# Retention group norm on ScalarE activations that sum as they go, and the state multiply on VectorE

**Profiler page.** How to read it: one execution, slowest core, us unless ns; L and a number is a source line. 1 busy time by engine, 2 the same in 40 slices (tenths; PEclk the granted TensorE clock), 3 DMA queues, 4 the chain that set the end, 5 groups by cost and what they waited for, 6 DMA issues and landing times.

```text
span 4761.1 us, 60424 instructions; the slowest of 8 cores (4708.7 to 4761.1 us)
## 1 busy us (share of the span) xinstructions
PE 3279.4 (69%) x17604; PEld 1575.0 (33%) x17604; DVE 2011.4 (42%) x4977; ACT 1261.5 (26%) x2276; POOL 1382.1 (29%) x1187
## 2 busy tenths in 40 slices
PE   0768585867868585777566667858586667768574
PEld 0334242333334242333223333324243333334231
DVE  1444435344454545353434354454534253444433
ACT  0223232312323232322222222323232222323221
POOL 0323142332313242333222232314232232314232
PEclk9979697878879697888778788979798788879797
DMA  4658375756758475767886756747485766658496
GB/s 75 112 86 137 77 114 112 111 103 109 120 96 137 85 112 115 111 109 120 150 120 122 105 99 109 124 93 118 95 120 119 111 111 110 116 99 141 87 141 121
DMA packets 457097, 529.44 MB, mean 111 GB/s; under 512 B 12296, under 2 KB 430728, under 8 KB 456776
## 3 DMA queue, kind: packets, MB, share of 16 engines
q0 software_dynamic: 412848, 405.99, 58.8%
q1 hardware_dynamic: 43928, 119.57, 7.4%
HBM read 894.78 MB, written 36.70 MB: 196 GB/s over the span
## 4 chain that ended last, share of the span: by engine, by line
PE 40%; DMA 22%; DVE 18%; issue 11%; POOL 5%; ACT 1%; DVEq 1%; POOLq 0%; ACTq 0%; SPq 0%
PE ps L536 35%; DMA ring<-w_in 18%; PE ps L511 2%; POOL uwt L890 2%; DVE f L677 1%; DMA ring<-w_out 1%; DVEq L127 1%; DVE f L936 1%; DVE small L498 1%; DVE h L615 1%; DVE f L853 1%; DVE small L842 1%; DVE small L840 1%; POOL accmx L940 1%; DMA Gscr<-Lt 1%
## 5 line engine op out<-in xcount | busy, mean ns | idle before, releaser
L536 PE MATMUL ps<-ring,hT 128*128 128x512 bf16 (+1 forms) x9152 | 2169.4, 396 | 397.0 <-DMA ring<-w_in 358.2
L536 PEld LDWEIGHTS ps<-ring,hT 128*128 128x128 bf16 x9152 | 914.7, 103 | 1518.2 <-issue 689.1
L361 POOL DMA_DIRECT2D ring<-w_in x306 | 277.0, 906 | 1090.5 <-PE ps L536 661.3
L511 PE MATMUL ps<-cmat,ybr 128*128 128x128 bf16 x816 | 99.9, 261 | 626.5 <-DVE ybr L907 362.8
L936 DVE SCALAR_TENSOR_TENSOR f<-tm,ps 128x512 f32<-128x512 bf16 x264 | 181.3, 688 | 663.7 <-PE ps L536 596.4
L923 ACT ACTIVATE tm<-ps 128x512 bf16<-128x512 f32 x396 | 233.0, 597 | 740.3 <-PE ps L536 740.3
L536 PE MATMUL ps<-ring,brT 128*128 128x512 bf16 x1584 | 420.0, 419 | 5.1 <-DMA ring<-w_branch 4.8
L511 PEld LDWEIGHTS ps<-cmat,ybr 128*128 128x128 bf16 x816 | 65.4, 113 | 735.4 <-issue 719.2
L519 ACT COPY brT<-ps 128x512 bf16<-128x512 bf16 x204 | 120.2, 590 | 667.3 <-PE ps L511 667.3
L361 POOL DMA_DIRECT2D ring<-w_branch x108 | 81.5, 754 | 709.8 <-PE ps L536 613.5
L677 DVE TENSOR_TENSOR f<-ps,biasT 128x512 f32<-128x512 f32 x264 | 162.2, 682 | 294.9 <-PE ps L669 294.9
(11 more groups left out here) (108 smaller groups left out, 3632.6 us busy)
## 6 DMA issues: line engine op xcount, KB each, us to landing
ring<-w_in POOLq DMA_DIRECT2D x288, 1024.0 KB, 11.4
ring<-w_branch POOLq DMA_DIRECT2D x108, 512.0 KB, 7.6
ring<-w_out POOLq DMA_DIRECT2D x36, 1024.0 KB, 10.2
xs<-xr SPq DMA_DIRECT2D x34, 512.0 KB, 3.1
xt<-xs SPq DMA_DIRECT2D x34, 512.0 KB, 5.9
xt<-x SPq DMA_DIRECT2D x32, 512.0 KB, 4.0
xr<-x SPq DMA_DIRECT2D x32, 512.0 KB, 4.5
xr<-xs SPq DMA_DIRECT2D x32, 512.0 KB, 4.9
```

Source lines behind the costliest of these rows:

```text
L361: S.add("pool", lambda e, src=src, nkc=nkc, ncols=ncols, slot=slot: e.dma_start(out=ring[slot].t[:, 0:nkc, 0:ncols], in_=src), writes=[rin ...
L511: ins = e.transpose(out=psb[:, k * 128:(k + 1) * 128], in_=ap, identity=ident)
L536: ins = e.matmul(ps.t[:, 0:ncols], lhsT=lhs_aps[kc], rhs=wt.t[:, kc, 0:ncols], start=(kc == 0), stop=(kc == nkc - 1))
```

**Timings so far.**

| what | value |
|---|---|
| time, median of 2 runs (lowest to highest) | 4847.36 us (4768.39 to 4926.33) |
| the profiled execution's own time; its span | 4762.63 us; 4761.1 us |
| TensorE busy, granted clock | 69%, 0.833 |
| VectorE, ScalarE, GpSimd busy | 42%, 26%, 29% |
| chain that ended last: TensorE, DMA, VectorE, GpSimd | 40%, 22%, 18%, 5% |
| state add on VectorE (L798), mean of one | 690 ns, x60 |
| state multiply on GpSimd (L800), mean of one | 1040 ns, x60 |

**Reference program.**

```python
def step(state, kv):
    return gamma_chunk * state + kv, state
_, prev_states = lax.scan(step, jnp.zeros_like(chunk_kv[0]), chunk_kv)
cross = jnp.einsum('bnihd,nbhde,hi->bnihe', qc, prev_states, xi)
o = (inner + cross).astype(jnp.float32)
mu = jnp.mean(o, axis=-1, keepdims=True)              # 4 heads of 128
var = jnp.mean(jnp.square(o - mu), axis=-1, keepdims=True)
o = (o - mu) * lax.rsqrt(var + GN_EPS)
# ... later: yr = o * silu(rg), then the branch projection
```

**Change tried.** Three things. The multiply of the retention state by its decay moves from GpSimd to VectorE. In the group norm, one copy and one square of 512 columns on ScalarE and two reductions on VectorE become four copies and four squares of 128 columns, each with a sum in `accum_out`. The subtraction and the multiplication of 512 columns on VectorE become one small VectorE instruction (minus mean times inverse deviation) and four ScalarE activations of 128 columns with scale and bias. An assertion on the schedule is also added; it makes no instruction.

```diff
-                    S.add("pool", lambda e, tz=tz: e.tensor_tensor(
+                    S.add("dve", lambda e, tz=tz: e.tensor_tensor(
                         out=Zst.t[:].rearrange("p (h c) -> p h c", h=4), in0=tz.t[:].rearrange("p (h c) -> p h c", h=4),
                         in1=g128b, op=ALU.mult), reads=[tz.b, cf.b], writes=[Zst.b])
...
-                S.add("act", lambda e, osb=osb, op_=op_: e.copy(out=osb.t[:], in_=op_.t[:, :]), reads=[op_.b], writes=[osb.b])
-                S.add("act", lambda e, osb=osb, sq=sq: e.activation(out=sq.t[:], in_=osb.t[:], func=AF.Square), reads=[osb.b], writes=[sq.b])
-                S.add("dve", lambda e, osb=osb, sm=sm: e.tensor_reduce(out=sm.t[:, 0:4], in_=osb.t[:].rearrange("p (h c) -> p h c", h=4),
-                                                                       axis=AX.X, op=ALU.add), reads=[osb.b], writes=[sm.b])
-                S.add("dve", lambda e, sq=sq, sm=sm: e.tensor_reduce(out=sm.t[:, 4:8], in_=sq.t[:].rearrange("p (h c) -> p h c", h=4),
-                                                                     axis=AX.X, op=ALU.add), reads=[sq.b], writes=[sm.b])
+                for hd in range(4):
+                    sl = slice(hd * 128, (hd + 1) * 128)
+                    S.add("act", lambda e, osb=osb, op_=op_, sm=sm, sl=sl, hd=hd: e.activation(
+                        out=osb.t[:, sl], in_=op_.t[:, sl], func=AF.Identity, accum_out=sm.t[:, hd:hd + 1]),
+                        reads=[op_.b], writes=[osb.b, sm.b])
+                for hd in range(4):
+                    sl = slice(hd * 128, (hd + 1) * 128)
+                    S.add("act", lambda e, osb=osb, sq=sq, sm=sm, sl=sl, hd=hd: e.activation(
+                        out=sq.t[:, sl], in_=osb.t[:, sl], func=AF.Square, accum_out=sm.t[:, 4 + hd:5 + hd]),
+                        reads=[osb.b], writes=[sq.b, sm.b])
...
                 rsqrt_small(sm.t[:, 12:16], sm.t[:, 4:8], tmp, 4, [sm.b])
-                S.add("dve", lambda e, osb=osb, sm=sm: e.tensor_tensor(
-                    out=osb.t[:].rearrange("p (h c) -> p h c", h=4), in0=osb.t[:].rearrange("p (h c) -> p h c", h=4),
-                    in1=sm.t[:, 0:4].unsqueeze(2).broadcast_to([128, 4, 128]), op=ALU.subtract), reads=[osb.b, sm.b], writes=[osb.b])
-                S.add("dve", lambda e, osb=osb, sm=sm: e.tensor_tensor(
-                    out=osb.t[:].rearrange("p (h c) -> p h c", h=4), in0=osb.t[:].rearrange("p (h c) -> p h c", h=4),
-                    in1=sm.t[:, 12:16].unsqueeze(2).broadcast_to([128, 4, 128]), op=ALU.mult), reads=[osb.b, sm.b], writes=[osb.b])
+                S.add("dve", lambda e, sm=sm: e.scalar_tensor_tensor(out=sm.t[:, 8:12], in0=sm.t[:, 0:4], scalar=-1.0, in1=sm.t[:, 12:16],
+                                                                     op0=ALU.mult, op1=ALU.mult), reads=[sm.b], writes=[sm.b])
+                for hd in range(4):
+                    sl = slice(hd * 128, (hd + 1) * 128)
+                    S.add("act", lambda e, osb=osb, sm=sm, sl=sl, hd=hd: e.activation(
+                        out=osb.t[:, sl], in_=osb.t[:, sl], func=AF.Identity, scale=sm.t[:, 12 + hd:13 + hd], bias=sm.t[:, 8 + hd:9 + hd]),
+                        reads=[osb.b, sm.b], writes=[osb.b])
```

More of the change, by code:

```diff
@@ L595, in load_x @@
             else:
+                assert xs_b[l - 1][gb].writers, "schedule error: layer input read before the previous layer stored it"
                 S.add("sp", lambda e: e.dma_start(out=dst.t[:], in_=xs_d[l - 1][s, n * 128:(n + 1) * 128, :]),
```

**Outcome.** Slower: a run takes 5.0% more time than it did.

The changed kernel is slower: ratio 1.0502 to the kernel before, 95% interval 1.0458 to 1.0547. Its median is 5041.97 us over 11 runs (4983.43 to 5198.74), beside 4771.59 us over 10 runs of before; the medians hold executions in which one die ran at a lower granted clock, and the ratio leaves those out. On the 4763 us of the profiled execution before, 1.0502 is 5002 us, +239 us (218 to 261 us by the interval). The profiled execution after took 4985.22 us, 222.6 us more than the one before.

A forecast was written before the change was run, and what follows sets the result against it. The prediction took the group norm's chain to bound the kernel, its blocks not overlapping in ScalarE's queue: +195 us, less 20 us or so for the state multiply, about +170 us on 4763 us, so 4930 us, 8 in 10 between 4850 and 5020.

The forecast's parts named there:

- That this stretch is on the path: In the group norm, first ScalarE copy to fourth gate multiply, 30.85 us: whatever lengthens it is added to the span.
- The size of a block: In the group norm: 10.3 us a block without overlap, 42.5 us for four and the last multiply, +195 us in all.
- The state multiply: Retention state's decay multiply, on VectorE about 0.69 us against 1.04 us on GpSimd, without handover: returns 20 us or so.
- The strongest way to no slowdown: In the norm, ScalarE overlaps reads and dependent starts: 0.28 us per activation, 7.9 us a block, 4770 us; within 2%: 0.14.

**Why the prediction was right in direction and short in size.**

**The main cause: ScalarE's queue makes the four blocks of a superblock follow one another.** The change put the normalizing activations, which need VectorE's statistics, on ScalarE ahead of the next block's statistics. ScalarE works in order, so it waits for VectorE in each block before it can begin the next. A block then takes 10.08 us (first copies at 2243.05 and 2253.13): 3.71 us of copies and squares with sums, 4.21 us in which ScalarE waits for VectorE's small chain, 2.16 us until the next block starts. Before, ScalarE ran ahead and VectorE set the pace at 6.77 us. From ScalarE's first copy of a superblock to GpSimd's last gate multiply a core spends, in all 18 superblocks, 521.6 us before and 718.5 us after, +196.9 us of the 239 us lost (5.02% of 4763 us). With the same instructions and the statistics of all blocks put first, this sum is 441.9 us and the time 0.994 of the kernel before (0.987 to 1.001): the work on ScalarE isn't the cost, its order is. With the normalization alone back on VectorE the ratio is 1.0024; with the statistics alone back there, and the normalization still waiting on ScalarE, it is 1.0324.

**That this stretch is on the path: right.** The prediction said that whatever lengthens the norm of a superblock is added to the span, since the gate multiplies stand ahead of the next weight load in GpSimd's queue. The stretch grew by 196.9 us, and the time from its end to the next attention scores stayed (1642.0 and 1641.8 us), so it was paid in full. One reading in it was wrong: it had TensorE wait 16.58 us for weights right behind the stretch. That is the load's own time on the chain; in the kernel before TensorE itself stood idle there for 5.87 us, worked, and stood idle again for 4.35 us. The predicted sum doesn't use this figure.

**The size of a block: right, by errors that cancel.** Predicted were 10.3 us, four blocks and the last multiply at 42.5 us, and +195 us in all; measured are 10.08 us, 42.0 us and +196.9 us; that the totals meet so closely is in part luck. The eight activations with sums were put at 0.51 us each, 4.1 us; they started 0.46 to 0.49 us apart and took 3.71 us. What is left of the 10.3 us for VectorE's chain and the handovers, 4.5 us, measured 4.21 us. The four normalizing ones were sized after a cast of that width, 0.276 us, and put at 1.7 us; they take 0.493 us each, 2.25 us in all, and the next block starts 2.16 us after the first of them. The superblocks of four grew by 11.6 us, as predicted, the two short ones by 5.9 us instead of 4.5. The squares of the same width, with a constant scale, took 0.309 us; what the normalizing ones have beyond that is a scale and a bias read from a tile, though no run varies this alone. The Trainium skill ("ScalarE: Activation LUTs", "What ACT_TABLE_LOAD costs") gives 186 ns + 0.833 ns a column, and about 93 ns more for each such operand; that makes 479 ns here, an estimate from that page, and this trace agrees (493 ns).

**The state multiply: wrong, and this is the step that failed.** The prediction let it return 20 us, since VectorE needs 0.69 us for what took GpSimd 1.04 us. The time from the first state add to the last masked score didn't move (198.1 and 198.3 us): three handovers got shorter, but the fourth multiply, which nobody on VectorE had waited for, now stands in VectorE's own queue. And the multiply had held GpSimd's queue, which the prediction left out. Without it the next weight load of 1 MB is issued 20.9 us earlier, while the next superblock's activations are being loaded, and these land in 5.8 us instead of 4.0 us (the loads of x; 7.6 instead of 5.9 us for those of xs). Moved alone in the kernel before, the multiply costs 0.99% (0.76 to 1.23%), 47 us, and VectorE's wait for the pre-norm (the RMS norm of the next superblock, which stands ahead of the state add in its queue) grows from 72.0 to 110.6 us; with a one-column copy on GpSimd that waits for the same state add, and the multiply still on VectorE, the ratio is 1.0003 and the wait 71.7 us. So the term is about -47 us where the prediction had +20, and that is the gap between the forecast of +170 us and the 239 us measured. In the changed kernel itself, to put the multiply back on GpSimd took the ratio from 1.0502 to 1.0425, some 37 us. The Trainium skill ("DMA: Bandwidth & Descriptors", "Rules for kernel authors") says that transfers issued from different engines run on the same 16 DMA engines and interleave; the landing times of this trace agree (5.8 against 4.0 us, with the weights issued by GpSimd and the activations by SyncE).

**The sum closes.** The change of the norm's stretch (first copy to last gate multiply, 18 superblocks), plus 47 us where the multiply is on VectorE, against the ratio on 4763 us with its 95% interval:

| kernel | norm's stretch, us | with the multiply, us | measured, us |
|---|---|---|---|
| the change | +196.9 | +244 | +239 (218 to 261) |
| the multiply back on GpSimd | +196.8 | +197 | +202 (182 to 222) |
| normalization back on VectorE | -22.9 | +24 | +11 (-5 to 28) |
| statistics back on VectorE | +107.5 | +155 | +154 (129 to 180) |
| statistics of all blocks first | -79.7 | -33 | -29 (-60 to 3) |

**The strongest way to no slowdown,** as the prediction had it, was that ScalarE overlaps dependent activations and reads so that each costs 0.28 us. It didn't come about: the starts lie 0.46 us apart in the copies and 0.49 us in the squares.

What stays open: where the rest of the 47 us lies. VectorE's wait for the pre-norm makes some 38 us of it, and the interval (36 to 59 us) allows for anything from nothing to some 20 us more.

**What to carry to other kernels.**

On an engine that works in program order, an instruction that waits for another engine holds all that stands behind it: when work is moved there, put the independent parts of all blocks ahead of the first part that waits (here the norm of four blocks went from 42.2 to 25.6 us with the same instructions). Before an instruction is taken off an engine that also issues transfers, look at what its queue will issue earlier, and which transfers on the path that will meet. A busy share that falls (VectorE from 42% to 38%, GpSimd from 29% to 26%) said nothing of the time here.

**What the hardware showed that was not expected.**

- Each activation with a sum is two instructions, and the read of the sum took 0.19 us, some 70% of the 0.27 us of the 128 columns that it belongs to. The two overlap: such pairs started 0.46 us apart.
- An activation of 128 columns took 0.31 us as a square with a constant scale, and 0.49 us with scale and bias from a tile.
- With the normalization back on VectorE, a VectorE instruction of four columns took 869 ns in the mean where it had taken 163 ns: it ran beside GpSimd's gate multiply of 1.15 us and ended with it (2165.85 against 2165.83 us). The VectorE instruction has two inputs (the same four columns of one tile in SBUF, multiplied by themselves), and GpSimd's multiply reads two tiles there. The Trainium skill ("SBUF — State Buffer", "Who interferes with whom") says that a VectorE instruction with two inputs in SBUF contends with a GpSimd instruction that reads SBUF; these rows agree.
